# Two units behind a norm taken as one pair in eight PSUM banks, with all hi tiles written before the tiles

## The diff under test

Behind the five norms that feed units, `fresh_pair` takes the first two units together, the first in banks 0 to 3, the second in banks 4 to 7. Its order is: all 64 hi products (WH and WL with XH) of the first unit, half of those of the second, the 32 low products (WH with XL) of the first, the rest of the second's hi products, and the second's low products. ScalarE writes all eight XH and then all eight X. VectorE finishes all `off` and `scale`, splits the second unit's weights (`ahead`), and then writes XL in five steps. Whoever reads the second unit's result reads banks 4 to 7. The number of matmuls is the same.

```diff
+            def fresh_pair(u, count):
+                def products(r, part, ks):
+                    for k in ks:
+                        pe.wait_ge((xh_ready, xl_ready)[part], count + k + 1)
+                        for c in range(2):
+                            for n, (w, a) in enumerate((((WH, XH), (WL, XH)), ((WH, XL),))[part]):
+                                for h in range(2):
+                                    mm = pe.matmul(PS[:, 4 * r + 2 * c + h, 0:HALF], w[:, r, k, c * P:c * P + P],
+                                                   a[:, k, h * HALF:(h + 1) * HALF],
+                                                   start=(k == 0 and part == 0 and n == 0),
+                                                   stop=(k == UK - 1 and part == 1))
+                            if part and k == UK - 1:
+                                mm.then_inc(half_done, 1)
+                pe.wait_ge(lo_ready, u + 2)
+                products(0, 0, range(UK))
+                pe.wait_ge(lo_ready, u + 3)
+                products(1, 0, range(UK // 2))
+                products(0, 1, range(UK))
+                products(1, 0, range(UK // 2, UK))
+                products(1, 1, range(UK))
...
 # ScalarE, layer_norm
-                for d in range(KT):
-                    act.wait_ge(scaled, 5 * n + (d + 1) // 2 + 1)
-                    for dst, done in ((XH, xh_ready), (X, x_ready)) if n < 5 else ((X, x_ready),):
+                for dst, done in ((XH, xh_ready), (X, x_ready)) if n < 5 else ((X, x_ready),):
+                    for d in range(KT):
+                        act.wait_ge(scaled, 5 * n + (d + 1) // 2 + 1)
                         act.activation(dst[:, d, :], X[:, d, :], ACT.Identity, bias=LNB[:, n, d:d + 1],
                                        scale=LNG[:, n, d:d + 1]).then_inc(done, 1)
...
 # VectorE, layer_norm
                 scale(0)
                 scale(1)
-                low(0)
-                off(2)
-                scale(2)
-                low(1)
-                off(3)
-                scale(3)
-                off(4)
-                scale(4)
-                low(2)
-                low(3)
-                low(4)
+                for g in range(2, 5):
+                    off(g)
+                    scale(g)
                 if next_units:
                     ahead(UB[next_units] // 2, 1)
+                    for d0, d1 in ((0, 2), (2, 4), (4, 6), (6, 7), (7, 8)):
+                        low(d0, d1)
```

More of the change, by code:

```diff
@@ L639, in ffn, with pair @@
             def ffn(n, ln):
-                def pair(i, fresh):
-                    unit(i * 2 + UB[f"in{n}"], 0, UK, 0, XH, XL, True, True,
-                         (h_ready, i + 11 * n) if n or not fresh else None, fresh)
+                def pair(i, free, fresh=None):
+                    unit(i * 2 + UB[f"in{n}"], 0, UK, 0, XH, XL, True, True, free, fresh)
                     unit(i * 2 + (UB[f"in{n}"] + 1), 1, UK, 0, XH, XL, True, True, (gate_ready, i + (11 * n + 1)))
-                pair(0, (xh_ready, xl_ready, KT * ln))
                 if n == 0:
+                    pair(0, None, (xh_ready, xl_ready, 0))
                     bias_line()
-                with pe.Fori(1, 11) as i:
-                    pair(i, None)
+                else:
+                    fresh_pair(UB[f"in{n}"], KT * ln)
+                    pair(1, (gate_ready, 11 * n + 1))
+                with pe.Fori(2 if n else 1, 11) as i:
+                    pair(i, (h_ready, i + 11 * n))
                 def outs(i, fresh):
@@ L711, in head_unit @@
                 def head_unit(j):
[L712 to L715, removed]
+                    free = ((g_ready, 0), (rope_in, 1), (rope_in, 2 if h else 1), (v_ready, 1), (v_ready, 2), (g_ready, 1))[j]
+                    unit(h * 6 + (UB["ret_in"] + j), j % 2, UK, 0, XH, XL, True, True, (free[0], h * 2 + free[1]))
                 def score(jb, bank):
@@ L726, in v_turned @@
                     mm.then_inc(vtr_done, 1)
-                head_unit(0)
                 if h:
+                    head_unit(0)
                     states_by_q(h - 1, 1)
-                head_unit(1)
+                    head_unit(1)
+                else:
+                    fresh_pair(UB["ret_in"], KT)
                 head_unit(2)
@@ L805, in _ @@
             layer_norm(3)
-            plain("q", 4, q_ready, 0)
+            fresh_pair(UB["q"], KT * 4)
+            for j in (2, 3):
+                unit(UB["q"] + j, j % 2, UK, 0, XH, XL, True, True, (q_ready, 2 * j - 3))
             for c in range(2):
@@ L1084, in rope_tile @@
                     half(j, c)
-                    act.activation(halves(RX[:, c, :]), tile_ps(c), ACT.Copy,
+                    act.activation(halves(RX[:, c, :]), tile_ps(c, 0 if h or j == 0 else 4), ACT.Copy,
                                    scale=1.0 if j == 0 else DK ** -0.5).then_inc(rope_in[c], 1)
@@ L1194, in _ @@
             uq, uk = UB["q"] // 2, UB["kv"] // 2
[L1195 to L1202, removed]
+            for j in range(4):
+                for c in range(2):
+                    act.wait_ge(half_done, 4 * uq + 2 * j + c + 1)
+                    act.activation(halves(QT[:, 2 * j + c, :]), tile_ps(c, 4 if j == 1 else 0), ACT.Copy, scale=DH ** -0.5
+                                   ).then_inc(q_ready[c], 1)
+                ahead(uq + 1 + j // 2, j % 2)
             for j in range(8):
@@ L1348, in scale, with low @@
                                       ALU.mult).then_inc(scaled, 1)
[L1350 to L1354, removed]
+                def low(d0, d1):
+                    dve.wait_ge(x_ready, KT * n + d1)
+                    dve.tensor_tensor(XL[:, d0:d1, :], X[:, d0:d1, :], XH[:, d0:d1, :].bitcast(F32), ALU.subtract
+                                      ).then_inc(xl_ready, d1 - d0)
                 dve.wait_ge(msq_ready, n + 1)
@@ L1408, in pair @@
                             dve.wait_ge(hl_ready, i * 2 + (FT * n))
-                        dve.tensor_tensor(halves(HF[:, c, :]), halves(SG[:, c, :]), tile_ps(c), ALU.mult
+                        dve.tensor_tensor(halves(HF[:, c, :]), halves(SG[:, c, :]),
+                                          tile_ps(c, 4 if n and isinstance(i, int) else 0), ALU.mult
                                           ).then_inc(h_ready[c], 1)
```

## The computation

```python
def layer_norm(x, g, b):
    xf = x.astype(jnp.float32)
    mu = jnp.mean(xf, -1, keepdims=True)
    var = jnp.mean(jnp.square(xf - mu), -1, keepdims=True)
    return ((xf - mu) * lax.rsqrt(var + LN_EPS) * g + b).astype(x.dtype)

def post_norm(x, fx, g, b):
    return layer_norm(DEEPNORM_ALPHA * x + fx, g, b)

def swiglu(x, w_in, w_out):
    gate, up = jnp.split(x @ w_in, 2, axis=-1)
    return (jax.nn.silu(gate) * up) @ w_out
```

## The kernel as it stood

| what | value |
|---|---|
| time, median of 3 | 2471.32 us (2469.53 to 2472.0) |
| the profiled execution's own time | 2467.85 us |
| its span | 2466.0 us |
| TensorE matmul busy | 2378.3 us, 96% |
| VectorE busy | 1006.9 us, 41% |
| ScalarE busy | 805.6 us, 33% |
| mean granted TensorE clock | 0.989 of full |

### One profiled run, no edit

The page is one execution under the profiler, slowest core; times in us unless marked ns, Lnnn a source line. Parts: engine busy times, 40 slices in busy tenths (PEclk is TensorE's granted clock), DMA queues, the critical chain, the costliest instruction groups (busy, mean ns, idle before and its releaser), DMA issues.

```text
span 2466.0 us, 45016 instructions
## 1 busy us (share of the span) xinstructions
PE 2378.3 (96%) x19391; PEld 2248.4 (91%) x19391; DVE 1006.9 (41%) x1240; ACT 805.6 (33%) x1021; POOL 72.0 (3%) x147
## 2 busy tenths in 40 slices
PE   8999998999999999999998999998998988999997
PEld 8999998898988989999998999998886578999997
DVE  3232335355454753333335233335114675333244
ACT  3322224445445342222224222214112644222222
POOL 1000000101111000000000000000000000000000
PEclk9999999999999999999999999999999999999999
DMA  5522223445455322222222222222797922222221
GB/s 174 123 87 100 79 93 110 159 177 201 148 196 173 103 69 103 85 96 87 83 94 84 87 85 102 78 95 83 274 348 284 399 104 73 98 85 91 92 89 53
DMA packets 62307, 317.21 MB, mean 129 GB/s; under 512 B 7691, under 2 KB 7739, under 8 KB 40675
## 3 DMA queue, kind: packets, MB, share of 16 engines
q1 hardware_dynamic: 46226, 260.13, 29.2%
q0 software_dynamic: 15952, 55.22, 7.0%
HBM read 287.37 MB, written 27.95 MB: 128 GB/s over the span
## 4 chain that ended last, share of the span: by engine, by line
PE 87%; DVE 4%; DMA 3%; ACT 2%; issue 1%; SPq 1%; POOL 0%; ACTq 0%; DVEq 0%; POOLq 0%
PE PS L618 71%; PE PS L595 7%; DMA WR<-w_in 2%; PE PS L772 1%; PE PS L779 1%; PE PS L885 1%; DMA KPG<-cache_kt 1%; PE PS L897 1%; PE PS L874 1%; DVE X L1341 1%; PE PS L719 1%; DVE XL L1353 1%; DVE X L1347 1%; PE PS L817 1%; PE PS L697 1%
## 5 line engine op out<-in xcount | busy, mean ns | idle before, releaser
L618 PE MATMUL PS<-XH,WH 128*128 128x260 f32 x3776 | 766.2, 284 | 4.9 <-ACT SG L972 2.2
L618 PE MATMUL PS<-XH,WL 128*128 128x260 f32 x3776 | 760.8, 283 | 0.0
L618 PE MATMUL PS<-XL,WH 128*128 128x260 f32 x3776 | 759.4, 283 | 0.0
L1279 DVE TENSOR_TENSOR WL<-WR,WH 128x2048 fp32r<-128x2048 f32 x184 | 421.6, 2291 | 814.6 <-ACT WH L949 811.1
L618 PEld LDWEIGHTS PS<-XH,WH 128*128 128x128 f32 x3776 | 582.5, 188 | 16.3 <-issue 14.7
L618 PEld LDWEIGHTS PS<-XH,WL 128*128 128x128 f32 x3776 | 581.9, 188 | 0.0
L618 PEld LDWEIGHTS PS<-XL,WH 128*128 128x128 f32 x3776 | 580.5, 188 | 0.0
L949 ACT ACTIVATE WH<-WR 128x2048 fp32r<-128x2048 f32 x179 | 341.8, 1910 | 443.2 <-PE PS L618 315.5
L618 PE MATMUL PS<-HH,WH 128*128 128x260 f32 x1344 | 272.6, 284 | 5.8 <-DVE X L1288 5.8
L618 PE MATMUL PS<-HH,WL 128*128 128x260 f32 x1344 | 270.2, 282 | 0.0
L618 PE MATMUL PS<-HL,WH 128*128 128x260 f32 x1344 | 269.7, 282 | 0.0
(11 more groups left out here) (220 smaller groups left out, 1797.8 us busy)
## 6 DMA issues: line engine op xcount, KB each, us to landing
WR<-w_in SPq DMA_DIRECT2D x88, 1024.0 KB, 4.8
WR<-w_out SPq DMA_DIRECT2D x32, 1024.0 KB, 4.9
WR<-w_ret_in SPq DMA_DIRECT2D x24, 1024.0 KB, 4.8
SB<-state POOLq DMA_DIRECT2D x32, 512.0 KB, 5.5
state_s<-SB POOLq DMA_DIRECT2D x32, 512.0 KB, 5.0
PG<-cache_kt SPq DMA_DIRECT2D x32, 512.0 KB, 4.7
KPG<-cache_kt SPq DMA_DIRECT2D x32, 512.0 KB, 7.6
PG<-cache_v SPq DMA_DIRECT2D x32, 512.0 KB, 5.8
```

Of the source, the lines that this page charges most:

```text
L618: mm = pe.matmul(PS[:, base + 2 * c + h, 0:HALF], w[:, r, k, c * P:c * P + P], tile(a, k0 + k, h), start=(first and k == 0 and n == 0), st ...
L1279: dve.tensor_tensor(WL[:, r, :, :], WR[:, r, :, :], WH[:, r, :, :].bitcast(F32), ALU.subtract).then_inc(lo_ready, 1)
```

## Measured

The kernel now needs 0.68% less time.

The changed kernel takes 2453.74 us (median of 4 runs, 2451.59 to 2457.76), against 2470.43 us of the kernel before run beside it: a ratio of 0.9932, 95% interval 0.9916 to 0.9948, 16.7 us less. The profiled executions differ by about as much: a span of 2449.8 us against 2466.0 us, 16.2 us.

The account below looks back on a forecast made before the run. TensorE was taken to bound the kernel behind the norms; four norms at 2.4 to 3.1 us plus one at 3.9 to 4.6 save 13.5 to 17 us, giving 2455.5 us, range 2449 to 2464.

Parts of the forecast that it names:

- TensorE bounds this stretch, so what it does not wait is gained.: Behind a norm, TensorE feeds all other work; 4.53 us of the retention norm's first unit are not work.
- There is always a hi product to do.: First two units behind a norm: same starting XH tile, but hi products fill the 1.83 us wait for XL.
- The second unit's WL arrives just in time.: Retention norm: WL there at about 415.2 us, the first unit's 64 hi products end at 415.5.
- XL may come 2 us later.: Retention norm: XL comes near 421 us, its last tile is wanted only at about 422.8.
- Two sets of banks remove 0.55 us a norm.: Before the second unit: the 0.55 us wait for ScalarE to empty banks goes, eviction running under the second's products.
- The low clock at the start costs 1.4 us.: Retention norm, first unit's 64 hi products: 1.4 us added for the low clock, so they end at 415.5.
- the 2.4 to 3.1 predicted: Gain in us at the retention norm and three others: 2.4 if low clock costs 2.15, 3.1 without short gaps.
- 3.9 to 4.6: Gain in us at the norm whose first unit took 17.59 us at a clock of 0.81.
- the sum predicted for the five norms, 13.5 to 17 us: Whole kernel: four norms at 2.4 to 3.1 us each, plus one at 3.9 to 4.6.
- The strongest way to slower, a clock that stays low through the pair,: All five norms: some 18 us lost in each, 2560 us; slower by over 0.2% had chance 0.03.

## Afterwards

### Why the prediction was right, and where a term of it was off

The main cause: behind each of the five norms TensorE waited in the middle of its first unit for the low parts XL, then for its banks to be emptied before the second. With the hi products of both units to do meanwhile, it waits for neither. Over the five pairs of units it idled 11.87 us in the kernel before and 0.01 us in the changed one, of a gain of 15.6 us in these pairs and 16.7 us in the medians (2470.43 to 2453.74). The other 3.7 us of the pairs were waits as well, not clock. An idle time in the profile is less than what a wait costs: behind norm 1 the wait for XL held the products up by 2.0 us, with 1.83 us shown as idle. And the time at the lower clock was about 20 us over the five pairs in both kernels.

- **TensorE bounds this stretch, so what it does not wait is gained.** Right. The stretches between the pairs kept their length within 0.5 us, but for the attention, which got 1.2 us shorter.
- **There is always a hi product to do.** Right; both orders that were undone for it were needed. With the first unit taken to its end before the second, the kernel took 2461.76 us; with ScalarE writing XH and X tile by tile, 2461.59 us. Each gives back 8 of the 16.7 us, and they need not add up: either one leaves TensorE waiting for another engine. The low parts that VectorE leaves out of its chain were not put back alone, so what that step is worth by itself is not shown.
- **The second unit's WL arrives just in time.** Right: predicted at 415.2 us in the retention norm, it was there at 415.44, and the first unit's hi products ended at 416.98 where 415.5 was predicted. The margin is 0.6 to 1.5 us over the five norms. How much hangs on it shows with WL written after XL: 2498.06 us, slower than before the change.
- **XL may come 2 us later.** Right: the last XL behind the first norm ends at 421.03 us (418.98 before), and TensorE reaches its products some 3 us after that, since half of the second unit's hi products stand before them.
- **Two sets of banks remove 0.55 us a norm.** The idle time went, but with the banks alone the kernel took 2469.58 us against 2470.18, which can't be told from no change: the wait for XL was still there, and the clock fell behind it more often. The banks earn their place by making room for the second unit's products while the first is unfinished. That room is worth about half of the gain: with two sets of banks, but no product of the second unit before the first was done, the kernel still took 8.4 us less than before.
- **The low clock at the start costs 1.4 us.** This is the term that was mis-sized. Two units at full clock take 2 x 11.54 = 23.1 us; the pair behind the retention norm took 25.57, with no idle time in it, so 2.5 us went to the clock: 24 matmuls ran at the lower level, against 13 before. Thus that norm gave 2.1 us, less than the 2.4 to 3.1 predicted. Behind the other norms the same excess was 1.5 to 2.0 us, and three of them gave 3.1 us, the top of the range; the norm that had lost most gave 4.1, inside 3.9 to 4.6. The waits, on the other hand, came to about 3.1 us a norm, the upper end of 2.4 to 3.1: summed over the five norms the clock cost as much after as before (about 20 us at the lower level), so the 15.6 us of the pairs are waits. The clock took more behind the first norm and less behind the third, where the second stretch at the lower level went with the wait for XL. That the sum predicted for the five norms, 13.5 to 17 us, was met near its middle is in part luck, as a clock that took more and waits that gave more offset each other. The forecast of 2455.5 us is 15.8 us off 2471.32, within that sum though a little above its middle, 15.25; no term is given for the difference.
- **The strongest way to slower, a clock that stays low through the pair,** did not come: behind the retention norm it rose 5.3 us after the start, the longest of the five.

How long the clock stays low is not a constant of the code. The same 3.88 us of idle time ahead of the first product was followed by 13 slow matmuls behind norm 1 in the kernel before and by 24 in the changed one, and within the changed kernel by some 14 to 24 over the five norms. The Trainium skill, "TensorE: Matmul & The Clock Gate", Part 1, says that the number of slow matmuls at a start varies between runs of one kernel. These traces agree as far as they go; two executions of one kernel are not among them.

### What to carry to other kernels

When operands are split in hi and low parts, order the work by when the parts can exist: all products that need only hi parts first, those of a second unit as filling, and the low products last. Spare accumulator banks are worth having for that filling; used for the wait that they themselves remove, they gave nothing measurable here. Let every producer follow the same order, and check which of its outputs the consumer now wants next: here the weights' low part, written behind the five steps of XL, turned the gain into a loss of 28 us. A stall of TensorE is to be priced with the clock that may fall behind it.

### What was not expected of the hardware

A wait of only 1.83 us, with dense matmuls before it, was followed by a second stretch at the lower clock, some 3 to 4 us long. It came behind one norm of five in the kernel before (1.84 us of wait, the window's clock 0.81) and behind four of five with the banks alone (0.88 over the pair). Behind norms 1, 2 and 4 of the kernel before, waits of 1.83 to 1.84 us left the clock up (0.94 to 0.95 over the pair). So waits of nearly the same length did and did not bring the clock down, and a small saving can vanish in that: with the banks alone 3.2 us of idle time went while busy time grew by 3.8 us, in the one execution that was profiled.
